# The last gate product by passes, with sigmoids ahead of squares

**Profiler page.** How to read it: one execution, slowest core, us unless ns; L and a number is a source line. 1 busy time by engine, 2 the same in 40 slices (tenths; PEclk the granted TensorE clock), 3 DMA queues, 4 the chain that set the end, 5 groups by cost and what they waited for, 6 DMA issues and landing times.

```text
span 1155.8 us, 16143 instructions; the slowest of 8 cores (1150.0 to 1155.8 us)
## 1 busy us (share of the span) xinstructions
PE 1094.1 (95%) x6472; PEld 898.6 (78%) x6472; DVE 699.1 (60%) x969; ACT 418.8 (36%) x541; POOL 53.9 (5%) x64
## 2 busy tenths in 40 slices
PE   3898999999999999899999999999998899999996
PEld 1577888888888888688888888757778899888775
DVE  4997666667666765524324244524767864657886
ACT  4433223222331322221121144353554234356865
POOL 0000000000000000000000023000011200110000
PEclk9899999999999999899999999999999899999999
DMA  7012221222323122742141121110025542799990
GB/s 233 19 53 75 92 82 66 91 99 84 105 79 110 73 73 108 253 167 91 37 164 53 52 70 65 42 37 19 3 73 145 135 131 54 219 343 320 346 321 19
DMA packets 56030, 132.85 MB, mean 115 GB/s; under 512 B 29035, under 2 KB 31083, under 8 KB 50708
## 3 DMA queue, kind: packets, MB, share of 16 engines
q1 hardware_dynamic: 53296, 124.14, 32.8%
q10 hardware_dynamic: 2660, 7.67, 2.2%
HBM read 116.59 MB, written 15.20 MB: 114 GB/s over the span
## 4 chain that ended last, share of the span: by engine, by line
PE 79%; DVE 10%; ACT 4%; issue 3%; DMA 2%; SPq 1%; POOL 0%; DVEq 0%; ACTq 0%
PE psum L1066 18%; PE psum L1070 18%; PE psum L1072 18%; PE psum L1071 18%; PE psum L1061 2%; PE psum L1063 2%; PE psum L1062 2%; DMA up_full<-in_ffn_up 2%; DVE low_slot L2450 1%; DVE sub_t L2285 1%; ACT high_slot L1883 1%; DVE sub_x L2289 1%; DVE xs L2073 1%; DVE b_full L2092 1%; DVE b_low L2082 1%
## 5 line engine op out<-in xcount | busy, mean ns | idle before, releaser
L1070 PE MATMUL psum<-b_high,up_high 128*128 128x512 f32 x616 | 241.6, 392 | 9.3 <-DVE up_low L2123 3.5
L1071 PE MATMUL psum<-b_low,up_high 128*128 128x512 f32 x616 | 240.9, 391 | 0.0
L1072 PE MATMUL psum<-b_high,up_low 128*128 128x512 f32 x616 | 240.9, 391 | 0.0
L1070 PEld LDWEIGHTS psum<-b_high,up_high 128*128 128x128 f32 x616 | 116.4, 189 | 36.1 <-issue 7.7
L1070 PE MATMUL psum<-unit_high,down_high 128*128 128x512 f32 x352 | 138.1, 392 | 5.1 <-DVE down_low L2158 5.1
L1604 ACT ACTIVATE up_high<-up_full 128x1024 fp32r<-128x1024 f32 (+1 forms) x66 | 76.8, 1194 | 179.5 <-DVE up_full L2117 140.8
L1071 PE MATMUL psum<-unit_low,down_high 128*128 128x512 f32 x352 | 137.7, 391 | 0.0
L1072 PE MATMUL psum<-unit_high,down_low 128*128 128x512 f32 x352 | 137.6, 391 | 0.0
L1072 PEld LDWEIGHTS psum<-b_high,up_low 128*128 128x128 f32 x616 | 116.4, 189 | 24.6
L1071 PEld LDWEIGHTS psum<-b_low,up_high 128*128 128x128 f32 x616 | 116.5, 189 | 23.9
L2123 DVE TENSOR_TENSOR up_low<-up_full,up_high 128x1024 fp32r<-128x1024 f32 (+1 forms) x66 | 90.4, 1398 | 4.8 <-ACT up_high L1604 2.4
(11 more groups left out here) (321 smaller groups left out, 1638.6 us busy)
## 6 DMA issues: line engine op xcount, KB each, us to landing
slot<-in_tail SPq DMA_DIRECT2D x17, 2048.0 KB, 18.0
up_full<-in_ffn_up SPq DMA_DIRECT2D x44, 512.0 KB, 3.5
unit_full<-hid_scr SPq DMA_DIRECT2D x11, 1024.0 KB, 6.0
hid_scr<-stage SPq DMA_DIRECT2D x10, 1024.0 KB, 4.0
down_full<-in_ffn_w SPq DMA_DIRECT2D x16, 512.0 KB, 3.5
raw<-in_w_in ACTq DMA_DIRECT2D x13, 512.0 KB, 4.4
raw<-in_w_in SPq DMA_DIRECT2D x9, 512.0 KB, 3.5
xs<-in_xT SPq DMA_DIRECT2D x8, 512.0 KB, 15.1
```

The costliest lines, as they stand in the source:

```text
L1070: pe.matmul(acc, weights_high, high, start=first, stop=False)
L1071: pe.matmul(acc, weights_high, low, start=False, stop=False)
L1072: return pe.matmul(acc, weights_low, high, start=False, stop=last)
```

**Starting point.**

| what | before |
|---|---|
| median of 3 runs | 1160.64 us (1160.25 to 1277.28) |
| the profiled execution, its time | 1157.64 us |
| its span on the slowest core (core 4) | 1155.8 us |
| spans of the 8 cores | 1150.0 to 1155.8 us |
| TensorE busy (PE) | 1094.1 us, 95% |
| VectorE busy (DVE) | 699.1 us, 60% |
| ScalarE busy (ACT) | 418.8 us, 36% |
| TensorE's share of the chain that ended last | 79% |

**Reference program.**

```python
for i in range(DEPTH):                                   # DEPTH is 1
    h = h + 0.5 * swiglu(rms_norm(h, norm_ffn1[i]), ...)
    ...                                                  # mixing layer: RWKV-7 heads and a gated MLP
    h = h + y @ w_out[i]
    h = h + 0.5 * swiglu(rms_norm(h, norm_ffn2[i]), ffn2_w1[i], ffn2_w3[i], ffn2_w2[i])
    gate = jax.nn.sigmoid(rms_norm(h, norm_ple[i]) @ w_ple_gate[i])
    h = h + gate * (p[i] @ w_ple[i])
return rms_norm(h, norm_final)

def rms_norm(x, g):
    y = x * lax.rsqrt(jnp.mean(x * x, axis=-1, keepdims=True) + RMS_EPS)
    return y * g
```

**Modification.** The gate product of one piece was, for each of its 4 tiles of a part, high x high, low x high and high x low in turn, each waiting for the tokens' low part. Now `gate` runs for one part of a piece high x high for the 4 tiles and then high x low for the 4 tiles, waiting for the tokens' high part only, and a step of its own, `gate_low`, runs low x high for the 4 tiles. In part 0 the three `gate_low` steps follow the three `gate` steps; in part 1 each follows its own `gate`. The second turn stands behind the second piece instead of behind the first. On ScalarE the placing of the tokens' high part stands ahead of the first square of h, and the second placing ahead of the root. On VectorE the split of the second gate unit's first part stands ahead of the second add and of the first low part of the tokens, and that of its second part ahead of the tokens' second low part. After the gate, ScalarE's order is sigmoid 0, sigmoid 1, square 0, sigmoid 2, the load of the table for Sqrt, square 1, square 2; before, each of the first two sigmoids had its square right behind it. VectorE's products with the final gain are steps of their own, each later than before.

```diff
@@ -299,15 +299,16 @@
     GATES = (slice(0, NB), slice(NB, NB + NB // 2), slice(NB + NB // 2, 2 * NB))
     PE_END = [("up", LAST, 0), ("turn_hid", LAST - 1), ("up", LAST, 1), ("down_part", LAST - 1, 0, 0), ("turn_hid", LAST),
               ("down_part", LAST - 1, 0, 2), ("down", LAST, 0), ("down", LAST - 1, 1), ("turn", 0), ("down", LAST, 1),
-              ("gate", 0, 0), ("turn", 1), ("gate", 1, 0), ("gate", 2, 0), ("gate", 0, 1), ("gate", 1, 1), ("gate", 2, 1)]
+              ("gate", 0, 0), ("gate", 1, 0), ("turn", 1), ("gate", 2, 0), *[("gate_low", i, 0) for i in range(3)],
+              *[(kind, i, 1) for i in range(3) for kind in ("gate", "gate_low")]]
     gates = [splits("w_ple_gate", n) for n in range(2)]
     ACT_END = [*splits("w3", LAST), *splits("w2", LAST - 1), ("silu", LAST), ("turn_hid", LAST - 1), *splits("w2", LAST),
-               gates[0][0], ("turn_hid", LAST), gates[0][1], *gates[1], ("add", 0), ("turn", 0), ("add", 1), ("mean", 1),
-               ("turn", 1), ("gate_table",), ("gated", 0), ("gated", 1), ("gated", 2), ("final",)]
+               gates[0][0], ("turn_hid", LAST), gates[0][1], *gates[1], ("turn", 0), ("add", 0), ("add", 1), ("turn", 1),
+               ("mean", 1), ("gate_table",), ("gated", 0), ("gated", 1), ("square", 0), ("gated", 2), ("square", 1), ("final",)]
     late = splits("w2", LAST - 1)
     DVE_END = [*splits("w3", LAST), late[0], ("turn_hid", LAST - 1), late[1], ("hidden", LAST), *splits("w2", LAST),
-               ("turn_hid", LAST), gates[0][0], ("add", 0), gates[0][1], ("turn", 0), ("add", 1), gates[1][0], ("mean", 1),
-               ("turn", 1), gates[1][1], ("gated", 0), ("gated", 1), ("gated", 2), ("final",)]
+               ("turn_hid", LAST), gates[0][0], ("add", 0), gates[0][1], gates[1][0], ("add", 1), ("turn", 0), gates[1][1],
+               ("turn", 1), ("mean", 1), ("gated", 0), ("gated", 1), ("gain", 0), ("gated", 2), ("gain", 1), ("gain", 2), ("final",)]
     FREE_BANKS = (2, 3, 4, 5, 6, 7)
     for step in TAIL + PE_END:
         for q in range({"up": 1, "turn": 1, "turn_hid": 1, "turn_nat": 2, "mean": 1 if step == ("mean", 0) else 0,
@@ -1505,15 +1506,26 @@
                     done = split_products(to, nH[:, k, :], nL[:, k, :], high[:, k, :], low[:, k, :], k == 0, k == KD - 1)
                 done.then_inc(full(key), 1)
 
+            def gate_at(i):
+                n = (i + 1) // 2
+                return n, slice(GATES[i].start - n * NB, GATES[i].stop - n * NB)
+
             def gate(i, part):
-                key, n = (("gate", i, 0), 0), (i + 1) // 2
-                at = slice(GATES[i].start - n * NB, GATES[i].stop - n * NB)
+                key, (n, at) = (("gate", i, 0), 0), gate_at(i)
                 to = (claim(key) if part == 0 else bank_of(key))[:, 0:at.stop - at.start]
                 high, low = split_views("w_ple_gate", n)
+                pe.wait_ge(t["n_high"], KD + 4 * part + 4)
                 part_split(pe, "w_ple_gate", n, part)
+                for w in (high, low):
+                    for k in range(4 * part, 4 * part + 4):
+                        mm(to, nH[:, k, :], w[:, k, at], w is high and k == 0, False)
+
+            def gate_low(i, part):
+                key, (n, at) = (("gate", i, 0), 0), gate_at(i)
+                to, high = bank_of(key)[:, 0:at.stop - at.start], split_views("w_ple_gate", n)[0]
                 for k in range(4 * part, 4 * part + 4):
                     pe.wait_ge(t["n_ready"], KD + k + 1)
-                    done = split_products(to, nH[:, k, :], nL[:, k, :], high[:, k, at], low[:, k, at], k == 0, k == KD - 1)
+                    done = mm(to, nL[:, k, :], high[:, k, at], False, k == KD - 1)
                 if part == 1:
                     done.then_inc(full(key), 1)
 
@@ -1568,7 +1580,7 @@
                 if step[0] in parts:
                     parts[step[0]](*step[1:])
             tail = {"up": up, "mean": lambda i: mean_own() if i == 0 else None, "turn_hid": turn_hidden, "turn_nat": turn_natural_h,
-                    "down": down, "down_part": lambda j, n, f: down(j, n, f, f + 2), "turn": turn_h, "gate": gate}
+                    "down": down, "down_part": lambda j, n, f: down(j, n, f, f + 2), "turn": turn_h, "gate": gate, "gate_low": gate_low}
             for step in TAIL + PE_END:
                 if step[0] in tail:
                     tail[step[0]](*step[1:])
@@ -1937,9 +1949,7 @@
                     for j in (LAST, LAST - 1):
                         bank_read(act, (("up", j, 1), 0))
                 drain(key, gate_sig[:, at], take(key)[:, 0:at.stop - at.start], ACT.Sigmoid, scale=own_rstd[:, 1:2])
-                if i < 2:
-                    square_gated(i)
-                else:
+                if i == 2:
                     act.activation(warm[:], rms_eps[:], ACT.Sqrt)
 
             def final():
@@ -2052,7 +2062,7 @@
             place_out()
             tail = {"split": split_high, "mean": mean, "silu": silu_part, "turn_hid": down_copy,
                     "turn_nat": turn_natural_h, "add": square_half,
-                    "turn": lambda q: place_high((("turn", q), 0), "ple", q), "gate_table": gate_table, "gated": gate_sigmoid, "final": final}
+                    "turn": lambda q: place_high((("turn", q), 0), "ple", q), "gate_table": gate_table, "gated": gate_sigmoid, "square": square_gated, "final": final}
             for step in TAIL + ACT_END:
                 if step[0] in tail:
                     tail[step[0]](*step[1:])
@@ -2474,6 +2484,9 @@
                 bank_done(dve, (("turn", n), 0))
                 dve.wait_ge(t["half_sum"], 2)
                 dve.tensor_tensor(h_own[:, at], h_own[:, at], gate_sig[:, at], ALU.add).then_inc(t["gated"], 1)
+
+            def gain(i):
+                at = GATES[i]
                 dve.wait_ge(gain_ready, 16)
                 dve.wait_ge(t["gated"], 2 * i + 2)
                 dve.tensor_tensor(h_gain[:, at], h_own[:, at], gain_rows[:, at], ALU.mult).then_inc(t["gained"], 1)
@@ -2589,7 +2602,7 @@
                 split_low(1, part)
             place_out()
             tail = {"split": split_low, "mean": mean, "hidden": hidden, "turn_hid": hidden_low, "add": add_down,
-                    "turn": lambda q: place_low((("turn", q), 0), "ple", q), "gated": gate_add, "final": final}
+                    "turn": lambda q: place_low((("turn", q), 0), "ple", q), "gated": gate_add, "gain": gain, "final": final}
             for step in TAIL + DVE_END:
                 if step[0] in tail:
                     tail[step[0]](*step[1:])
```

**Forecast.** TensorE with two holes, then a ScalarE and VectorE chain, set the end; 1.84 us from the holes and about 1.1 us from the tail sum to 2.9 us saved, giving 1157.9 us, range 1155.6 to 1160.4 us.

**Effect.** The kernel needs nearly the same time, 0.34% less.

The changed kernel is faster, by a third of a per cent. Its median is 1158.30 us over 22 runs, beside 1162.76 us for the kernel before over 22 runs; the ratio is 0.9966 with a 95% interval of 0.9949 to 0.9982, that is 4.0 us of 1162.76 (2.1 to 5.9 us). Disturbed runs are left out of the ratio.

A forecast was written before the change was run, and what follows sets the result against it.

The forecast's parts named there:

- What bounds the end: Last 28 us: TensorE's 72 gate products, back to back except for two holes, then a ScalarE and VectorE chain to 1151.44.
- The holes: TensorE's waits before the first gate product (1.25 us) and at 1138.46 (0.59 us); both should close, saving 1.84 us.
- The stretch behind the last product: ScalarE and VectorE chain after the gate: shrinks by about 1.1 us, one sigmoid no longer waiting for the square ahead.
- The split of the second unit: VectorE's split of the second gate unit, ahead of the low part: done near 1134.2, over a microsecond before use.
- The way to end slower: Low passes or second half starve for one split and the low part: 3.4 us come back, time about 1161.2 us.

**Why the prediction was right, and where it was off.**

The main cause of the outcome: TensorE stood idle at the gate twice for VectorE, which made the tokens' low part and the split of the second unit one behind the other, after it had itself stood idle 2.03 us for the tokens' high part from ScalarE. Now the first products need the high part alone, which ScalarE places 0.93 us earlier (6.01 us from the mark instead of 6.94), and VectorE makes the split in the time in which it had waited. The low part comes 0.68 us later than before, but its first product stands over 4 us behind the first gate product, and nobody waits for it. Counted from the mark, the first down product of the last group, the last gate product ends at 18.02 us instead of 20.23. With both parts (the products by passes, and the new order of splits and placings) and no other edit, the sum of squares came 2.21 us earlier; with the products by passes alone it came 1.23 us later (25.73 against 24.50), with the new order of splits and placings alone 0.15 us earlier (both on the cores that kept the full clock). The rest, 1.36 us, is the order of sigmoids and squares behind the gate, which gave just that when it was the only edit. The sum of 3.56 us stands on all 8 cores, and the timed runs say 4.0 us (2.1 to 5.9). Not run alone is the earlier placing of the high part. Of the 1.37 us by which the first product starts earlier, 0.44 came with the passes and the old placing; the other 0.93 are as much as the high part comes earlier.

Point by point:

- What bounds the end: TensorE with two holes, then a chain of ScalarE and VectorE. Right; both holes are closed in the trace of after, and nothing replaced them. The prediction let the chain start at the last product, though. In both traces it leaves TensorE at the end of the first piece, 17.36 and 15.16 us from the mark; that piece gained the same 2.20 us, so the number did not suffer.
- The holes were priced at 1.25 + 0.59 = 1.84 us. Right mechanism, size off: 2.20 us. The idle times listed count from the modelled end of the last matmul, and a matmul's listed time (0.39 us) is longer than the 0.23 us until the next one starts. From start to start, the two holes are 1.37 us and 0.83 us: the first product starts 1.37 us earlier, and the product behind the second turn's transposes starts 0.36 us after them (1139.18 to 1139.54) where it was 1.19 us (1137.27 to 1138.46).
- The stretch behind the last product was to shrink by 1.1 us; it shrank by 1.36 (4.27 to 2.92). Before, the last sigmoid started 1.88 us after the last product (1149.05, product ended at 1147.17), since it stood behind the second square, which waits for VectorE; now it starts after 0.10 us. That is 1.78 us won; 0.43 us are given back, because the second square now stands behind the table load too (2.82 us from the last sigmoid's start to the sum, against 2.39). The prediction took 0.55 us for each of the two squares; the trace has 0.81 us for both with their read-outs, and that is most of the term's error.
- The split of the second unit was to be done over a microsecond before its use. It was done 0.87 us before (1137.36 and 1138.23): no wait, with less to spare than said. The prediction's own terms would have given that: the eight products ahead of that use, 0.23 us each, run from 1133.2 to 1135.0, and its split was done at 1134.2.
- The way to end slower, low passes or the second half starving for VectorE, did not come: the low part was ready at 1138.99 and read at 1140.58. But it points at the right place. With the passes and the old order of VectorE, TensorE did starve, for 2.27 us.
- What the prediction missed: it added the two holes as if each part of the edit closed its own. Each needs the other: the new order of splits and placings alone gave 0.15 us and the passes alone cost 1.23 us.
- The predicted time, 1157.9 us, is 0.4 us from the median of 1158.3. That is luck in part: the forecast was a saving of 2.9 us from 1160.64 (which gives 1157.7 and not 1157.9), while 22 runs of the kernel before have a median of 1162.76, and the saving was 3.6 us at the end of the kernel. The 2.1 us by which the start was too low hid a saving that was forecast too small.

The table load of ScalarE took 1.28 us in both kernels, and the small activation behind it started 0.01 us after its end; the sigmoid ahead of it had ended 0.02 us before its start (in the kernel before: 1149.50, 1149.52, 1150.80, 1150.81). The Trainium skill, page "ScalarE: Activation LUTs", section "What ACT_TABLE_LOAD costs", gives about 1.283 us for the load, with which the trace agrees, and about 1.38 us of drain with it, 2.66 us for each switch; here a switch took 1.31 us from the sigmoid's end to the next activation's start, and the measurement decides.

**What to carry to other kernels.**

When one engine waits for another at two points close together, look at the whole queue of the one that serves, not at each wait: bringing one piece of work forward only pays when something else in the same stretch can be had later. Order the products of a sum by when their operands are ready, the part that needs the slower engine last. And when a change at the end is worth a fraction of a per cent, measure from a mark just ahead of it on every core: here the sum's times from the mark agree to 0.03 us, while the spans of one execution differ by 11 us.

**What the runs showed of the hardware that was not expected.**

A wait can cost more than its length. In the two runs with one of the two parts ahead of the gate, TensorE stood idle for 2.27 us (products by passes alone) and 1.93 us (new order of splits and placings alone), with the clock at its full level of 2.4 GHz. At the end of the hole or up to 1.5 us behind it the granted clock fell to half, 1.2 GHz, on 4 of 8 cores in each run, and it came back while TensorE was busy all the time: 0.57 on average over 4 us on one core, 1.00 on another with the same instructions. Each fall cost some 1.6 us (27.29 against 25.73, and 25.94 against 24.35). The other 4 cores had the same hole and kept the full clock; why they did stays open. Behind the holes of 1.25 and 0.59 us no core of the kernel before fell, and none fell between the mark and the last product of the changed kernel. The Trainium skill, page "TensorE: Matmul & The Clock Gate", section "The HAM clock gate", says that the clock is passed on at half or at full rate and at nothing between; that agrees with the products 0.43 and 0.23 us apart.

Such falls also seem to make much of the scatter ahead of the change. In the 20 executions of the changed kernel that the ratio counts, the 160 spans of cores run from 1146.0 to 1163.1 us, and a core with a mean granted clock lower by 0.001 is longer by 1.2 us (a fitted line, correlation -0.73). In the profiled execution core 1 had 0.977 and 1159.6 us, core 5 had 0.985 and 1148.5 us. Core 1 ran at the half clock from 1018.3 to 1024.3 us, behind an idle time of 1.43 us that ended at 1016.91; core 5 held 1.00 from 1000 to 1020 us. The fitted line does not tell how much of the length is the falls and how much the waits ahead of them, and which waits bring the falls about was not tried.
